# A transformer block with a mixture of experts: output array filled in another stage, gates listed behind the first experts, flags folded into the roots, a match of 96 columns, no GpSimd drain at the last block's end

**Trace summary.** The page is one execution under the profiler, slowest core; times in us unless marked ns, Lnnn a source line. Parts: engine busy times, 40 slices in busy tenths (PEclk is TensorE's granted clock), DMA queues, the critical chain, the costliest instruction groups (busy, mean ns, idle before and its releaser), DMA issues. The chain is left out here.

```text
span 1221.7 us, 32532 instructions
## 1 busy us (share of the span) xinstructions
PE 1138.7 (93%) x13844; PEld 834.9 (68%) x13844; DVE 713.1 (58%) x1542; ACT 453.4 (37%) x943; POOL 364.8 (30%) x418
## 2 busy tenths in 40 slices
PE   4799999999999999899996999999999999999992
PEld 1799988888888877688875655555555555565651
DVE  1765554342287877664467566667666657555643
ACT  3842211211265655442220233444444434334332
POOL 0000000000210000010003447676667676665521
PEclk9899999999999999899996999999999999999997
DMA  9649854434377787542368899999999999999960
GB/s 377 272 144 319 301 166 142 142 129 153 121 249 229 188 244 130 155 132 103 122 243 361 329 403 408 406 407 406 405 408 407 405 406 406 403 406 405 405 261 20
DMA packets 99893, 339.65 MB, mean 278 GB/s; under 512 B 20751, under 2 KB 54311, under 8 KB 72035
## 3 DMA queue, kind: packets, MB, share of 16 engines
q1 hardware_dynamic: 74723, 297.82, 65.1%
q10 hardware_dynamic: 11776, 18.65, 5.1%
q0 software_dynamic: 13248, 21.08, 4.8%
HBM read 315.41 MB, written 35.16 MB: 287 GB/s over the span
## 5 line engine op out<-in xcount | busy, mean ns | idle before, releaser
L1954 POOL DMA_INDIRECT x<-x_rows,arena x96 | 102.2, 1065 | 96.6 <-DMA out<-x,arena 61.3
L2255 POOL DMA_INDIRECT out<-x,arena x96 | 97.1, 1012 | 98.3 <-DVE x L2427 68.3
L2477 PE MATMUL p_layers<-slot,xt 128*32 128x256 f32 x1920 | 107.6, 380 | 1.1 <-DMA slot<-in_w_gate_up 1.1
L2163 PE MATMUL p_a<-tokens_high,half_high 128*128 128x512 f32 (+1 forms) x272 | 101.8, 374 | 0.2 <-DVE half_low L715 0.2
L2164 PE MATMUL p_a<-tokens_low,half_high 128*128 128x512 f32 (+1 forms) x272 | 100.9, 371 | 0.0
L2165 PE MATMUL p_a<-tokens_high,half_low 128*128 128x512 f32 (+1 forms) x272 | 100.8, 371 | 0.0
L2239 POOL DMA_INDIRECT x<-out,arena x84 | 91.8, 1093 | 25.6 <-issue 25.6
L2304 ACT ACTIVATE arena<-x 128x256 f32<-128x256 f32 x96 | 40.0, 417 | 155.8 <-DVE x L2411 150.0
L2477 PEld LDWEIGHTS p_layers<-slot,xt 128*32 128x32 f32 x1920 | 63.1, 110 | 39.5 <-issue 2.0
L1167 DVE CUSTOM_DVE_ANT_0 prob<-p_s,low_home 128x597 f32<-128x597 f32 (+5 forms) x92 | 65.6, 751 | 30.5 <-PE p_s L1248 15.4
L516 POOL MEMSET folds<- 128x2 f32 x1 | 0.1, 101 | 271.6 <-ACT home L680 271.6
(11 more groups left out here) (408 smaller groups left out, 2657.9 us busy)
## 6 DMA issues: line engine op xcount, KB each, us to landing
slot<-in_w_gate_up SPq DMA_DIRECT2D x40, 1024.0 KB
raw<-in_w_ada SPq DMA_DIRECT2D x24, 1024.0 KB, 8.1
raw<-in_w_gate_up SPq DMA_DIRECT2D x24, 1024.0 KB
arena<-in_w_gate_up SPq DMA_DIRECT2D x22, 1024.0 KB
ahead<-in_w_gate_up SPq DMA_DIRECT2D x22, 1024.0 KB
ahead<-in_w_down SPq DMA_DIRECT2D x22, 1024.0 KB
slot<-in_w_down SPq DMA_DIRECT2D x22, 1024.0 KB
x<-in_w_gate_up SPq DMA_DIRECT2D x20, 1024.0 KB
```

The lines of the kernel that those rows point to most:

```text
L1954: pool.indirect_dma_start(s.xg[n % TURNS_OF_X][:, b, :], None, a.x_rows.rearrange("n g r -> (n g) r"), bass.IndirectOffsetOnAxis(ap=s.toke ...
L2163: pe.matmul(dst, high, w_high, start=start, stop=False)
L2255: pool.indirect_dma_start(out_slices, bass.IndirectOffsetOnAxis(ap=s.token[:, b, e:e + 1], axis=0), row_of(n, b), None, bounds_check=GROUP ...
L2477: last = pe.matmul(first_sums[quad(g), b, :], x.xt[n % 2][:, k, b, :], weights[:, r, 2 * g * ES:2 * (g + 1) * ES], start=(k == 0), stop=(k ...
```

**Starting point.**

| what | value |
|---|---|
| time, median of 3 runs | 1220.13 us (1217.8 to 1222.2) |
| the profiled execution: time, span | 1223.52 us, 1221.7 us |
| mean granted TensorE clock, as a share of full speed | 0.974 |
| TensorE busy, of the span | 1138.7 us (93%) |
| VectorE, ScalarE, GpSimd busy | 713.1, 453.4, 364.8 us |
| DMA, moved in all; mean | 339.65 MB; 278 GB/s |
| DMA at 560 to 580 us, 650 to 660 us, 700 to 720 us | 27, 419, 403 GB/s |
| fill of the output array | issued at 425.0 us, 17.6 us to landing |
| third gather of the first expert | issued at 666.43 us, used by VectorE at 669.76 us |
| first matmul of the experts, first reload of a slot | 667.62 us, 674.85 us |
| small VectorE steps of the last root chain, start to start | 0.2 us (1206.65, 1206.85, 1207.04) |
| TensorE busy in 400 to 440 us | 40.00 us |

**Computes.**

```python
x = x + gt1 * y                                   # y: the mixer's output projection
h2 = modulate(rmsnorm(x, g_norm2[i]), sh2, sc2)
lg = (h2 @ w_rg)                                  # group of experts: softmax, argmax of 4
le = (h2 @ w_re).reshape(n, N_GROUPS, EXPERTS_PER_GROUP)
top_w, top_i = lax.top_k(softmax(le_of_the_group), 2)
gate = top_w / sum(top_w) * pg_of_the_group
# for each expert e, on the tokens that chose it:
y_e = (silu(xb @ w_gate[e]) * (xb @ w_up[e])) @ w_down[e]
moe[token] += gate * y_e                          # scatter-add over tokens
x = x + gt2 * moe
return rmsnorm(x, g_final)
```

**Change tried.**

- The copy of the input to the output array is issued by SyncE in the mix stage and no longer by ScalarE in attention.
- The block of the experts' stage ends without GpSimd's drain.
- The gates' list is no longer made at the end of the mix stage: its code is made by VectorE beside the first expert, its matmuls stand behind the second expert's first layer (`place_gates`) and the first expert's second layer (`spread_gates`), and the gates are taken at the third expert.
- The flags go into scale and bias of the roots, one block of rows at a time; two VectorE steps leave `end_rows`. Four tables for this are made once (`norm_tables`).
- The match matrix has 96 columns and no longer 128.
- A Sqrt on a scrap column stands behind the last Silu; the sum of squares of the last but one expert stands one block earlier; the final gain's slices are loaded later; one memset of GpSimd stands later.

```diff
@@ attention, scalar
-                    if n == 3 * NT:
-                        act.dma_start(a.out, a.x_perm).then_inc(s.out_in, 16)
@@ mix, sync
                 load_chunk(sp, a, s.raw[0], s.loaded[0], 0, 0)
+                sp.dma_start(a.out, a.x_perm).then_inc(s.out_in, 16)
@@ mix, gpsimd
-                pool.memset(code[:, 0:NT, 2, :], 0.0).then_inc(coded, 1)
...
                 pool.wait_ge(chosen, 4)
+                pool.memset(code[:, 0:NT, 2, :], 0.0).then_inc(coded, 1)
@@ mix, vector
-                    tt(match[:, u:u + 4, :], iota.unsqueeze(1).to_broadcast([P, 4, P]), rk[:, u:u + 4].unsqueeze(2).to_broadcast([P, 4, P]),
+                    tt(match[:, u:u + 4, :], iota[:, 0:CAP].unsqueeze(1).to_broadcast([P, 4, CAP]), rk[:, u:u + 4].unsqueeze(2).to_broadcast([P, 4, CAP]),
...
-                gates = s.gates[:].rearrange("p k i -> p (k i)")
-                step(dve.tensor_copy(pieces[:, 0, :], gates))
...
-                dve.wait_ge(placed, 6)
-                step(dve.tensor_copy(s.gate, p_y[1][:, 1, 0:BLOCKS * NE].rearrange("p (b e) -> p b e", b=BLOCKS)))
@@ experts
-    with nc.Block() as block:
+    with nc.Block(no_gpsimd_drain=True) as block:
...
-            load_slices(sp, s.gain_slices, a.g_final, c_in)
...
+                if i - SLOTS + 1 == used_by(0, 2):
+                    load_slices(sp, s.gain_slices, a.g_final, s.first_in)
@@ experts, scalar: roots
-                act.activation(x.root[:, n % 2, b0:b1], src, ACT.Sqrt, scale=1.0 / D, bias=x.eps[:, 0:1]).then_inc(rooted, 1)
-                act.activation(x.half[:, n % 2, b0:b1], src, ACT.Identity, scale=-0.5 / D, bias=x.eps[:, 1:2]).then_inc(rooted, 1)
+                for b in range(b0, b1):
+                    one = slice(e, e + 1)
+                    act.activation(x.root[:, n % 2, b:b + 1], src[:, b - b0:b - b0 + 1], ACT.Sqrt, scale=s.root_scale[:, b, one], bias=s.root_bias[:, b, one]).then_inc(rooted, 1)
+                    act.activation(x.half[:, n % 2, b:b + 1], src[:, b - b0:b - b0 + 1], ACT.Identity, scale=s.half_scale[:, b, one], bias=s.half_bias[:, b, one]).then_inc(rooted, 1)
...
                 act.activation(silu, gate_up[:, :, 0, :], ACT.Silu).then_inc(silu_ok, 1)
+            act.activation(x.scrap[:], x.eps[:, 0:1], ACT.Sqrt)
@@ experts, vector: end_rows
-                c.step(tt(r, r, s.fin[:, b0:b1, e], ALU.mult))
-                c.step(tt(r, r, s.open[:, b0:b1, e], ALU.add))
@@ experts, vector
             turn_first_x()
             for n in range(NE):
+                if n == 2:
+                    take_gates()
...
+                if n == 0:
+                    code_gates()
+                    norm_tables()
                 hidden(n)
+                if n == 1:
+                    list_gates()
@@ experts, tensor: second_layer
-                        if b == 1:
+                        if b == 0:
                             add_squares(LAST - 1, 0)
@@ experts, tensor
             for n in range(NE):
                 first_layer(n)
+                if n == 1:
+                    place_gates()
...
                 if n >= 1:
                     second_layer(n - 1)
+                if n == 1:
+                    spread_gates()
```

**Effect.** New time over old: 0.9854, so faster.

The changed kernel took 1203.67 us (median of 4 runs, 1203.05 to 1204.42), the kernel before 1221.16 us (median of 4, 1217.8 to 1226.25). The ratio is 0.9854, with a 95% interval of 0.9818 to 0.9889: 17.5 us less by the medians. The four runs of the kernel before spread over 8.5 us, those of the changed one over 1.4 us. The profiled execution took 1203.87 us.

What follows compares the result with a forecast made beforehand. Bounds: the serial chain from routing to experts, and the weight stream that ends the experts' stage. Start with gates' matmuls -1, end of experts -2.5, drain -3, fill no change: -6.5 us, giving 1213.5 us, range 1209 to 1218.

Steps and rivals of the forecast that it cites:

- the drain: End of the program, after the last scatter's issue: removing GpSimd's drain saves 2 to 4 us, entered as 3 in the sum.
- start: Between routing and experts: without listing the gates, VectorE's first modulate comes 2 to 3 us earlier, at 663 to 664 us.
- tail: End of the experts: table load and small steps leave the root chains, split roots cost some; net about -2.5 us.
- the hole: First experts: gates' matmuls between two experts' layers, where TensorE has no idle time, delay the next reloads by 1.5 to 2 us.
- where the fill leaves, TensorE was full: no change: Attention: moving the output fill's 17.6 us to a stretch with idle DMA changes no time, as TensorE was full there.
- The narrower match: Before the experts: the smaller match matrix gives some 0.3 us more gain.
- split roots: Root chains at the end of the experts: doing the roots in separate blocks costs about 0.5 us.

**Why the prediction was wrong: faster as forecast, but by 17.5 us and not by 6.5.**

The prediction was 1213.5 us with a range of 1209 to 1218; the time was 1203.67 us, against 1221.16 before.

**The main cause.** Two parts of the change made all of the gain: the fill of the output array left attention, and GpSimd's drain left the end of the program. A kernel with these two parts alone took 1202.53 us, the whole change 1204.11 us beside it, and the kernel before 1226.56 us on that chip. The gates listed behind the first experts, the flags in the roots and the match of 96 columns gave nothing together: with them and without the two parts the kernel took 1.0011 times the time before (0.9977 to 1.0045). In the traces of before and after, attention is 12.0 us shorter and the end of the span 8.9 us. That the time fell, as forecast, is owed to the drain alone of what the forecast counted; its other 3.5 us, start and tail less the hole, came out as a loss.

**The step that failed: "where the fill leaves, TensorE was full: no change".** The window read for it (400 to 440 us, TensorE busy for all of it) was that of the fill. Its cost came 10 to 50 us after it had landed. While the copy of 4 MB ran, from 425.0 to 442.6 us, SyncE took 18.21 us to issue four loads of values that take 4.06 us without it; the tiles of biases behind them came late, and VectorE waited 3.80 us at 456 us and 7.77 us at 493 us. Before the second wait four more loads took 9.73 us to issue, against 2.59 in the changed kernel. Small stores from ScalarE stand beside that issue (4 KB at 464.42 us, DMA 0.98 busy at 31 GB/s behind it); the changed kernel has the same stores and no wait, so with the fill gone they cost nothing. What share of the stall is the stores' was not tested. TensorE stood idle behind these waits, and its granted clock was 0.87 in 480 to 520 us, against 1.00 in the changed kernel. The last score matmul started at 521.0 us; with the fill in the mix stage it starts at 509.0. In three profiles with the whole fill in attention the four loads took 17.82 to 19.46 us and VectorE waited 5.6 to 12.4 us for biases; in five with the fill in the mix they took 2.88 to 4.22 us and it waited for none. That the copy was issued from ScalarE and the loads from SyncE did not keep them apart. The Trainium skill, DMA: Bandwidth & Descriptors, section "Issuing engines are not separate DMA queues", says that DMAs run on the same 16 DMA engines and interleave, whichever engine started them; the trace fits this, 18.21 us beside the copy against 4.06. In time the move alone gave 4.4 us by the medians (ratio 0.9949, 0.9922 to 0.9975), less than the 12.0 us in those traces. A stall that differs from run to run would explain that, and it fits the spread: kernels with all or half of the fill in attention spread over 8.5 to 15.7 us, in 4 to 31 runs each, those with it in the mix over 1.4 to 7.8 us, in 4 to 10 runs each. It was not followed run by run. With only half of the fill in attention most runs were as slow as before while the profiled one had no stall; so how the cost grows with the bytes stays open.

**The term that was mis-sized: the drain, estimated at 2 to 4 us.** Before the change the span ended 11.6 us after the last scatter's issue, after it 2.7 us. All nine profiles show the same, with the change's other parts or without them: 11.6 to 11.8 us in the five with the drain, 2.7 us in the four without. Put back alone into the changed kernel it cost 7.9 us by the medians (1212.03 against 1204.11 us). The prediction read about 7 us without work at the end and gave 3 of them to the drain in its sum, with no row that gave the rest to anything else. The trace shows more: 9.7 us in which it has no work of any engine and no DMA traffic (1212.0 to 1221.7).

**The start: right in direction, wrong in size.** It was said that without the list of gates the experts would begin 2 to 3 us earlier. VectorE does start 2.3 us sooner after the first gather (7.03 us after its issue, against 9.37), but the first expert's weights, issued last in a stretch where DMA moves 417 GB/s (640 to 650 us), land at 655.01 us, some 2 us after the first tokens are transposed, and TensorE waits for them. From the first gather to the first matmul it is 10.78 us, against 11.13: 0.35 us. The forecast had no term for these weights; their landing had been hidden behind the work that was taken away. The narrower match, put at 0.3 us, can hold at most the 0.2 us by which the stretch before the first gather is shorter.

**The hole that the gates' matmuls were to leave between the first experts' layers: said to be 1.5 to 2 us, measured 2.9.** The stretch from the first matmul of the experts to the last expert's second layer grew from 525.6 to 528.5 us, and is 525.4 us in the kernel that has only the fill and the drain changed. Of the 3.0 us between those two traces, 2.3 have come up by the middle of the third expert's first layer. The gates' matmuls, which the forecast had in mind, are 1.2 of them: they take 0.92 and 0.37 us, less than the 1.46 and 0.55 us they took before, and delay what follows by 1.0 and 0.2 us. Another 0.6 us no term stood for: ScalarE waits until 691.74 us for the final gain's slices, which SyncE now issues at 687.21 us, and TensorE stands for 0.53 us until ScalarE has made the squares behind them. The first expert's first layer takes 0.5 us longer, for an open reason. The other 0.7 us come after 1020 us, where TensorE waits for weights. The slices' issue, 2.09 us, also stands before the next reload; DMA moves 371 GB/s in 680 to 700 us, against 407 with only the fill and the drain changed. These are readings of the traces; no run makes the small moves one by one.

**The tail: right in direction, 1.1 us and not 2.5.** A table load of 1.28 us and two small VectorE steps in each chain of roots were to go, for 0.5 us of split roots. The table load is off the chain. The term that was too small is that of the split roots, put at 0.5 us: the roots of three blocks, one at a time, take ScalarE from 1186.92 to 1188.47 us, 1.55 us where two instructions took 0.42, and in the last chains VectorE waits 1.06 us for ScalarE's roots, where it waited 0.87 us. That is some 1.5 us in all. From the last expert's second layer to the last scatter it is 15.72 us, against 16.86.

The sum of the traces: attention -12.0, mix -0.2, start -0.35, experts +2.9, tail -1.1, end -8.9, together -19.7 us, the difference of the two spans. The other parts of the change, to which the prediction gave 3.5 of its 6.5 us, are a loss of 1.5 us in the traces (spans of 1202.0 and 1200.5 us for the whole change and for the fill and the drain alone).

**What to carry to other kernels.**

A bulk copy that nobody waits for is not free where small loads run ahead of an engine: look at how long the queues take to issue those loads beside it, and for waits on them well after the copy has landed, and not only at the busy share while it runs. Read the distance from the last work to the end of the span as a term of its own. Before work is taken from a chain, ask which transfer was hidden behind that work.

**What the runs showed of the hardware that was not expected.**

- A copy of 4 MB within device memory, issued from ScalarE, made four small loads on SyncE's queue take 17.82 to 19.46 us to issue, against 2.88 to 4.22 us without it. VectorE's waits for the biases loaded behind them came up to 50 us after the copy had landed; the second of the two waits is in two of the three profiles.
- The drain of GpSimd at the end of the last block puts 8.9 us between the last scatter and the end of the span (11.6 against 2.7 us), and 7.9 us into the time.
- Runs of one kernel spread more with a bulk copy beside small loads: over 8.5 to 15.7 us with all or half of the fill in attention, over 1.4 to 7.8 us with it in the mix. That the stall in attention makes the difference fits, but was not shown run by run.
